# A streaming-encoder layer on eight cores: ScalarE keeps the last scan state one step later, the last head's steps lie over two chunks, and VectorE does the pooling that GpSimd did

## The chip, the cores and the metric

The kernel runs on the 8 cores of one Trainium2 chip, each with its own engines: TensorE (PE) for matmuls, VectorE (DVE), ScalarE (ACT), GpSimd (POOL) and SyncE (SP), which here only issues DMAs. Each core computes 64 of the 512 positions; nothing is exchanged between cores. The metric is the time of one launch in microseconds (us), that of the slowest core.

## The reference, cut to what matters

```python
mod = silu(c) @ ada_w + ada_b                       # six vectors of 2048
h = rms_norm(x, norm_mix_g) * (1 + sc1) + sh1
x_rnn, g_rnn, x_pool, g_br = split(h @ w_in + b_in)  # 2048, 2048, 1024, 4096 wide
xr = causal_dwconv(x_rnn, conv_w, conv_b)            # 4 taps
# RG-LRU, 8 heads of 256 channels
r, i = sigmoid(xr @ wa + ba), sigmoid(xr @ wx + bx)
log_a = 8 * r * log_sigmoid(lam)
a, inp = exp(log_a), sqrt(-expm1(2 * log_a)) * (i * xr)
ya = scan(h[t] = a[t] * h[t-1] + inp[t]) * gelu(g_rnn)
# pooling, groups of 256 channels with windows of 2, 4, 8, 16 positions
pooled = mean over the trailing window of x_pool - x_pool
yb = (pooled @ pool_w + pool_b) * pool_scale
merged = sigmoid(g_a) * (ya @ proj_a) + sigmoid(g_b) * (yb @ proj_b)
x = x + gt1 * (merged @ w_out)
h = rms_norm(x, norm_ffn_g) * (1 + sc2) + sh2
up = causal_dwconv(h @ w_up, ffn_conv_w, ffn_conv_b) # 3 taps, 2 x 5632 wide
x = x + gt2 * ((silu(u_act) * u_lin) @ w_down)
return rms_norm(x, final_g)
```

Everything is float32 in and out.

## The kernel before, in words

**Weights.** All weights stream from HBM once per core, in units of 128 x 2048 float32 (1 MB), 349 units in an order written out in `stream()`. SP issues the loads in that order (L495, on one hardware queue); each goes to a slot of a ring (`raw`, nine slots in the later part, `slots()`) and waits until the unit that held the slot before has been used. A unit is then split into two parts for exact float32 products on PE: ACT copies it to a rounded `w_hi` (`high`, L868; four slots there), DVE subtracts and writes `w_lo` over the raw values (`weight_low`, L1161), and PE runs three matmuls for each pair of operands (L589 to L591 and L595 to L597). `down` weights alone are used unsplit.

**Stages.** First the modulation vectors and the first norm. Then eight *periods*, h = 0 to 7, one for each head: ACT, DVE and PE each have their own written order of steps in a period. The heads work on all 512 positions, everything behind them on the core's own 64 positions (66 or 82 with the overlap). A head's steps are: ACT `z_out`, `seed`; DVE `convolve`; ACT `xr_high`, DVE `xr_low`; PE `lru_gates`; ACT `lru_decay` (sigmoids, tanh, exp, with two loads of a function table); DVE `lru_input`; ACT `lru_square`; DVE `lru_var`; ACT `lru_root`; DVE `lru_rooted`, `lru_scan`; ACT `keep_rec` (L950), which copies the last 66 positions of the scan to `h_rec`. In period h the steps from `lru_decay` on are those of head h - 1.

Behind the heads come the *chunks* `CH`, mostly of four units each: c = 0 is gr0 (inside period 7), c = 1 gr1, c = 2 xp0, c = 3 xp1, then gr2, gr3, gb0 (with the pool weights, `pw`, ahead of its four units), ga0, pb0, pa0 and so on. Inside a chunk k counts the units. The last head's steps stand among the units of c = 1 and c = 2. A product's rows leave PSUM by `rows_out` (ACT), PE transposes them (`turn`, L762), and `after_turn` makes use of them: for xp chunks ACT writes `xp` (L996).

**Pooling.** `windows(j)` on GpSimd masks `xp` (L530), adds shifted copies of it (L537, one to four doublings), multiplies by the inverse count (L541) and subtracts (L543). ACT rounds `pooled` to `pooled_hi` in the middle of the chunk that comes two behind (L1121), waiting for GpSimd, and `pooled_low` on GpSimd (L550) makes the low part. PE's `pool_product` (with `pw`) needs both.

What sets the order is thus the code's own order on each engine, and semaphores between them; SP's order is that of the stream.

## Time and profile before

| | us |
|---|---|
| median of 3 timed runs | 1141.76 (1138.82 to 1142.21) |
| profiled execution, whole | 1145.8 |
| its span on the slowest core (core 4) | 1144.0 |
| spans of the 8 cores | 1118.0 to 1144.0 |
| busy: PE / DVE / ACT / POOL | 1008.5 / 796.2 / 595.0 / 28.2 |
| DMA: moved, mean rate | 369.42 MB, 323 GB/s |

The page's 40 slices have the DMA engines busy to 0.9 or more almost everywhere, with dips in the middle, and PE, DVE and ACT each partly idle. A busy share therefore says little; what counts is where the DMA engines themselves stand idle, and who kept them so. Spans of POOL are rough.

### The profile page before, as it was taken

Reading aid. Unit: us, or ns where it says so; the run is one execution under the profiler, and the core shown is the slowest. Engines: PE = TensorE matmul, PEld = TensorE weight load, DVE = VectorE, ACT = ScalarE, POOL = GpSimd, SP = SyncE. Lnnn points to the kernel's source line nnn. Section 1 sums busy time; section 2 is a strip of 40 time slices with the busy share of each in tenths; the row PEclk is TensorE's granted clock in tenths of the full one; section 3 lists DMA queues with packets and bytes.
Section 4 is the critical chain, followed back from the end, with each engine's and each line's share of the span. In section 5 each row is a group of like instructions: output and inputs, shape, how many; then the busy total and the mean of one; then the engine's idle time right before and its main releaser. Section 6 shows DMA issues by size and latency. Waiting matters only on the chain.

```text
span 1144.0 us, 11188 instructions; the slowest of 8 cores (1118.0 to 1144.0 us)
## 1 busy us (share of the span) xinstructions
PE 1008.5 (88%) x4424; PEld 604.1 (53%) x4424; DVE 796.2 (70%) x731; ACT 595.0 (52%) x542; POOL 28.2 (2%) x38
## 2 busy tenths in 40 slices
PE   4659699999999776879999999999998989888988
PEld 1116367776777433546556545555454445444454
DVE  2554489778778874867998887797576556756572
ACT  2140435653565638666776666674355334544352
POOL 0000000000000000250000000000000000000000
PEclk9759698888899988988999999999998999989989
DMA  9999999888989979998999999999999999999995
GB/s 291 340 343 335 343 329 320 274 281 294 322 271 327 337 271 316 309 327 272 341 344 338 345 341 342 338 343 342 341 338 347 335 345 347 333 346 346 335 341 186
DMA packets 55200, 369.42 MB, mean 323 GB/s; under 512 B 7884, under 2 KB 9836, under 8 KB 11116
## 3 DMA queue, kind: packets, MB, share of 16 engines
q1 hardware_dynamic: 55148, 368.70, 95.7%
q8 instruction: 35, 0.57, 0.2%
q14 instruction: 17, 0.14, 0.1%
HBM read 368.16 MB, written 0.52 MB: 322 GB/s over the span
## 4 chain that ended last, share of the span: by engine, by line
PE 31%; DMA 17%; DVE 6%; ACT 4%; POOL 2%; issue 1%; DVEq 0%; ACTq 0%; POOLq 0%
DMA raw<-w_ua 14%; PE ps L589 9%; PE ps L590 9%; PE ps L591 9%; DVE w_lo L1161 5%; ACT w_hi L868 3%; DMA raw<-w_pa 2%; DMA raw<-w_wo 2%; PE ps L738 2%; POOL win_a L537 1%; PE ps L759 1%; POOL win_b L537 1%; PE ps L754 0%; POOL pooled L543 0%; PE ps L778 0%
## 5 line engine op out<-in xcount | busy, mean ns | idle before, releaser
L1161 DVE TENSOR_TENSOR w_lo<-raw,w_hi 128x2048 fp32r<-128x2048 f32 (+1 forms) x209 | 467.8, 2254 | 125.1 <-ACT w_hi L868 124.5
L868 ACT ACTIVATE w_hi<-raw 128x2048 fp32r<-128x2048 f32 (+1 forms) x209 | 389.4, 1879 | 180.8 <-DMA raw<-w_ua 86.3
L590 PE MATMUL ps<-w_hi,h_hi 128*67 128x512 f32 (+2 forms) x704 | 286.2, 407 | 0.0
L591 PE MATMUL ps<-w_lo,h_hi 128*67 128x512 f32 (+2 forms) x704 | 285.4, 405 | 0.0
L589 PE MATMUL ps<-w_hi,h_hi 128*67 128x512 f32 (+1 forms) x480 | 196.3, 409 | 40.5 <-DVE w_lo L1161 40.2
L1175 DVE SCALAR_TENSOR_TENSOR acc<-raw,cact,acc 128x1024 f32<-128x1024 f32 x92 | 118.0, 1283 | 64.5 <-DMA raw<-ada_w 62.8
L591 PEld LDWEIGHTS ps<-w_lo,h_hi 128*67 128x67 f32 (+2 forms) x704 | 100.6, 143 | 69.6 <-issue 8.2
L590 PEld LDWEIGHTS ps<-w_hi,h_hi 128*67 128x67 f32 (+2 forms) x704 | 100.8, 143 | 61.9 <-issue 6.2
L589 PEld LDWEIGHTS ps<-w_hi,h_hi 128*67 128x67 f32 (+1 forms) x480 | 67.8, 141 | 100.6 <-DVE w_lo L1161 58.1
L589 PE MATMUL ps<-w_hi,h_lo 128*66 128x512 f32 (+1 forms) x224 | 93.1, 416 | 31.3 <-DVE w_lo L1161 31.3
L595 PE MATMUL ps<-h_hi,w_lo 128*128 128x512 f32 x256 | 110.7, 432 | 7.2 <-DVE h_lo L1154 3.9
L596 PE MATMUL ps<-h_hi,w_hi 128*128 128x512 f32 x256 | 107.6, 420 | 0.0
L597 PE MATMUL ps<-h_lo,w_hi 128*128 128x512 f32 x256 | 107.5, 420 | 0.0
L614 PE MATMUL ps<-raw,cact 128*32 128x512 f32 x352 | 57.1, 736 | 29.0 <-DMA raw<-ada_w 26.4
L738 PE MATMUL ps<-raw,uf 128*64 128x512 f32 x352 | 80.6, 599 | 0.0
L595 PEld LDWEIGHTS ps<-h_hi,w_lo 128*128 128x128 f32 x256 | 53.4, 209 | 34.0 <-issue 14.3
L874 ACT ACTIVATE sums<-ps 128x512 f32<-128x512 f32 x12 | 7.2, 600 | 107.8 <-PE ps L622 107.8
L589 PEld LDWEIGHTS ps<-w_hi,h_lo 128*66 128x66 f32 (+1 forms) x224 | 32.9, 147 | 57.5 <-DVE w_lo L1161 35.1
L597 PEld LDWEIGHTS ps<-h_lo,w_hi 128*128 128x128 f32 x256 | 53.4, 209 | 11.4
L596 PEld LDWEIGHTS ps<-h_hi,w_hi 128*128 128x128 f32 x256 | 53.7, 210 | 10.2
L1300 DVE TENSOR_TENSOR conv_l<-ps,par_ffn 128x256 f32<-128x256 f32 x11 | 4.7, 425 | 62.6 <-PE ps L759 62.5
L738 PEld LDWEIGHTS ps<-raw,uf 128*64 128x64 f32 x352 | 23.2, 136 | 43.1 <-issue 41.3
(158 smaller groups left out, 821.1 us busy)
## 6 DMA issues: line engine op xcount, KB each, us to landing
raw<-ada_w SPq DMA_DIRECT2D x96, 1024.0 KB, 18.7
raw<-w_ua SPq DMA_DIRECT2D x44, 1024.0 KB, 19.3
raw<-w_ul SPq DMA_DIRECT2D x44, 1024.0 KB, 20.7
raw<-w_dn SPq DMA_DIRECT2D x43, 1024.0 KB, 19.1
raw<-w_x SPq DMA_DIRECT2D x16, 1024.0 KB, 15.6
raw<-w_gr SPq DMA_DIRECT2D x16, 1024.0 KB, 11.8
raw<-w_gb SPq DMA_DIRECT2D x16, 1024.0 KB, 13.7
raw<-w_ga SPq DMA_DIRECT2D x16, 1024.0 KB, 14.4
```

Source lines behind the costliest of these rows:

```text
L537: own.done(pool.tensor_tensor(dst[:, :, first:], src[:, :, first:], src[:, :, first - step:POOLED - step], ALU.add))
L589: pe.matmul(out, a_lo, b_hi, start=start, stop=False)
L590: pe.matmul(out, a_hi, b_hi, start=False, stop=False)
L591: return pe.matmul(out, a_hi, b_lo, start=False, stop=stop)
L595: pe.matmul(out, w_l, b_hi, start=start, stop=False)
L596: pe.matmul(out, w_h, b_hi, start=False, stop=False)
L597: return pe.matmul(out, w_h, b_lo, start=False, stop=stop)
L614: mm = pe.matmul(ps[j * TILE:(j + 1) * TILE, ada_bank(i)], small["cact"][:, t:t + 1].broadcast_to([P, TILE]), w[:, j * MC:(j + 1) * MC], s ...
L738: mm = pe.matmul(ps[half, DOWN_BANK + n], uf[:, g % 2, t], down_weights(key, t), start=g == 0 and t < 2, stop=g == GROUPS - 1 and t >= QT - 2)
L868: act.activation(hi, full, ACT.Copy).then_inc(hi_made, 1)
L1161: v.tensor_tensor(lo, full, hi.bitcast(F32), ALU.subtract).then_inc(lo_made, 1)
L1175: v.scalar_tensor_tensor(s, w, c, s, ALU.mult, ALU.add).then_inc(mac, 1)
```

## The change

ACT: `keep_rec(h - 2)` now stands ahead of `lru_decay(h - 1)` in period h, in place of `keep_rec(h - 1)` at the period's end. Behind the heads `keep_rec(6)`, the last `keep_sums`, `rows_out(gr0)` and `lru_decay(7)` stand together behind the second unit of gr1 (before: `keep_sums` and `lru_decay` behind the first unit), `lru_square(7)` one unit later, `lru_root(7)` one unit later. DVE: `lru_input(7)`, `lru_var(7)`, `lru_rooted(7)` and `lru_scan(7)` each stand one unit later. GpSimd's `windows` moves to DVE, behind the first unit of the chunk two behind each xp chunk (gr2 and gr3), and the four low parts to DVE behind the last unit of gr3.

```diff
@@ gpsimd
-            own = Count(pool_step)
-            def windows(j):
...
-            def pooled_low(j):
...
-            pool.wait_ge(consts_in, 16)
-            for j in range(2):
-                windows(j)
-                pooled_low(j)
@@ scalar, periods
                 if h:
                     high(keys[0])
                     keep_sums(EARLY + h - 1)
+                    if h > 1:
+                        keep_rec(h - 2)
                     lru_decay(h - 1)
...
                 if 0 < h < HEADS - 1:
                     lru_root(h - 1)
-                if h:
-                    keep_rec(h - 1)
             high(keys[3])
@@ scalar, chunks
-                    if c == 1 and k == 0:
+                    if c == 1 and k == 1:
+                        keep_rec(HEADS - 2)
                         keep_sums(len(BLOCKS) - 1)
+                        rows_out(before)
                         lru_decay(HEADS - 1)
-                    if c == 1 and k == 1:
-                        rows_out(before)
-                    if c == 1 and k == 2:
+                    if c == 1 and k == 3:
                         lru_square(HEADS - 1)
-                    if c == 2 and k == 0:
+                    if c == 2 and k == 1:
                         lru_root(HEADS - 1)
@@ vector, new functions
+            def windows(j):
+
+                ts = slice(QT * j, QT * (j + 1))
+                if j == 0:
+                    v.wait_ge(consts_in, 16)
+                v.wait_ge(xp_made, j + 1)
+                step(v.tensor_tensor(xp[:, ts], xp[:, ts], each(const[:, MASK_AT:MASK_AT + POOLED], QT), ALU.mult))
+                for g in (2 * j, 2 * j + 1):
+                    gs = slice(2 * g, 2 * g + 2)
+                    src, width, bufs = xp[:, gs], 1, (win_a, win_b)
+                    for r in range(g + 1):
+                        dst, first = bufs[r % 2], 2 * width - 1
+                        step(v.tensor_tensor(dst[:, :, first:], src[:, :, first:], src[:, :, first - width:POOLED - width],
+                                             ALU.add))
+                        src, width = dst, 2 * width
+                    step(v.tensor_tensor(pooled[:, gs], src[:, :, POOLED - EXT:], each(inv_count(g), 2), ALU.mult))
+                    v.tensor_tensor(pooled[:, gs], pooled[:, gs], xp[:, gs, POOLED - EXT:], ALU.subtract
+                                    ).then_inc(pooled_made, 1)
+
+            def windows_low():
+                for g in range(len(WINDOWS)):
...
@@ vector, chunks
-                    if c == 1 and k == 1:
+                    if c == 1 and k == 2:
                         lru_input(HEADS - 1)
-                    if c == 1 and k == 3:
+                        modulation(len(BLOCKS) - 1)
+                    if c == 2 and k == 0:
                         lru_var(HEADS - 1)
-                        modulation(len(BLOCKS) - 1)
-                    if c == 2 and k == 1:
+                    if c == 2 and k == 2:
                         lru_rooted(HEADS - 1)
                         lru_scan(HEADS - 1)
...
+                    if k == 0 and CH[c - 2][0] == "xp" and c >= 2:
+                        windows(CH[c - 2][1])
+                    if k == 3 and chunk == ("gr", NQ - 1):
+                        windows_low()
```

The lines of the changed kernel lie 33 lower behind GpSimd's block (ACT's `high` is L835 there, DVE's `weight_low` L1128), so the order of an engine is shown before and after apart. ACT, from head 6's `xr_high` to the last head's `lru_square` (w_hi is `high`, h_rec `keep_rec`, sums `keep_sums`, rows `rows_out`), before:

```order
L946 ACT_TABLE_LOAD
L946 ACTIVATE var<-var 128x1024
L868 ACTIVATE w_hi<-raw 128x2048
L950 ACTIVATE h_rec<-var 128x132
L868 ACTIVATE w_hi<-raw 128x2048 x2
L874 ACTIVATE sums<-ps 128x512
L922 ACT_TABLE_LOAD
L922 ACTIVATE decay<-ps,par 128x512 x2
```

and now:

```order
L913 ACT_TABLE_LOAD
L913 ACTIVATE var<-var 128x1024
L835 ACTIVATE w_hi<-raw 128x2048 x4
L917 ACTIVATE h_rec<-var 128x132
L841 ACTIVATE sums<-ps 128x512
L938 ACTIVATE rows<-ps 66x512
L889 ACT_TABLE_LOAD
L889 ACTIVATE decay<-ps,par 128x512 x2
```

Three more roundings stand ahead of the copy of the scan, and one more unit (gr1's second) ahead of the long decay step.

DVE at the same place, from head 6's scan on (w_lo is `weight_low`, inp<-inp,xr `lru_input`, var<-xr,var `lru_var`, inp<-inp,var `lru_rooted`), before:

```order
L1259 SCALAR_TENSOR_TENSOR var<-decay,inp 128x512 x2
L1161 TENSOR_TENSOR w_lo<-raw,w_hi 128x2048 x3
L1240 TENSOR_TENSOR inp<-inp,xr 128x1024
L1161 TENSOR_TENSOR w_lo<-raw,w_hi 128x2048 x2
L1246 SCALAR_TENSOR_TENSOR var<-xr,var 128x1024
L1186 TENSOR_TENSOR mod<-ps,par 128x8
L1322 TENSOR_TENSOR hi_f<-hi_f,h_rec 128x4x66
L1161 TENSOR_TENSOR w_lo<-raw,w_hi 128x2048 x2
L1351 TENSOR_TENSOR h_hi<-hi_f,h_hi 128x4x66
L1251 TENSOR_TENSOR inp<-inp,var 128x1024
```

and now:

```order
L1226 SCALAR_TENSOR_TENSOR var<-decay,inp 128x512 x2
L1128 TENSOR_TENSOR w_lo<-raw,w_hi 128x2048 x4
L1207 TENSOR_TENSOR inp<-inp,xr 128x1024
L1153 TENSOR_TENSOR mod<-ps,par 128x8
L1128 TENSOR_TENSOR w_lo<-raw,w_hi 128x2048
L1289 TENSOR_TENSOR hi_f<-hi_f,h_rec 128x4x66
L1128 TENSOR_TENSOR w_lo<-raw,w_hi 128x2048
L1213 SCALAR_TENSOR_TENSOR var<-xr,var 128x1024
L1128 TENSOR_TENSOR w_lo<-raw,w_hi 128x2048
L1318 TENSOR_TENSOR h_hi<-hi_f,h_hi 128x4x66
L1128 TENSOR_TENSOR w_lo<-raw,w_hi 128x2048
L1218 TENSOR_TENSOR inp<-inp,var 128x1024
```

Each of the last head's steps stands one w_lo further down.

DVE around the pooling (hi_f and h_hi are the gated scan of gr1's channels and its low part), before, where ten w_lo in a row have nothing between them:

```order
L1322 TENSOR_TENSOR hi_f<-hi_f,h_rec 128x4x66
L1161 TENSOR_TENSOR w_lo<-raw,w_hi 128x2048 x2
L1351 TENSOR_TENSOR h_hi<-hi_f,h_hi 128x4x66
L1161 TENSOR_TENSOR w_lo<-raw,w_hi 128x2048 x10
L1322 TENSOR_TENSOR hi_f<-hi_f,h_rec 128x4x66
```

and now, from xp1's last two units and gr2's first to the beginning of the second pooling step:

```order
L1128 TENSOR_TENSOR w_lo<-raw,w_hi 128x2048 x3
L1326 TENSOR_TENSOR xp<-xp,const 128x328
L1332 TENSOR_TENSOR win_a<-xp 128x2x81
L1335 TENSOR_TENSOR pooled<-win_a,const 128x132
L1336 TENSOR_TENSOR pooled<-pooled,xp 128x132
L1332 TENSOR_TENSOR win_a<-xp 128x2x81
L1332 TENSOR_TENSOR win_b<-win_a 128x2x79
L1335 TENSOR_TENSOR pooled<-win_b,const 128x132
L1336 TENSOR_TENSOR pooled<-pooled,xp 128x132
L1128 TENSOR_TENSOR w_lo<-raw,w_hi 128x2048 x4
L1326 TENSOR_TENSOR xp<-xp,const 128x328
```

Eight small instructions stand ahead of the w_lo of gr2's second unit; twelve more stand ahead of gr3's second, and four behind gr3's last.

## Rows read from the trace of the kernel before

**Rows 1.** Cores: span, mean granted TensorE clock.
```profile
core 0: 1118.0 us, clock 0.942
core 4: 1144.0 us, clock 0.913
```
**Rows 2.** Stretches of core 4: length, busy (instructions), granted clock, DMA share, GB/s.
```profile
core 4: us, PE busy (x) PEld busy (x) DVE busy (x) ACT busy (x) POOL busy (x), PEclk, DMA share, GB/s
420.00:430.00 10.00, 7.21 (x28) 3.31 (x29) 4.49 (x2) 2.95 (x4) 0.00 (x0) 0.83 0.36 129
430.00:510.00 80.00, 59.26 (x255) 36.06 (x254) 51.69 (x31) 58.66 (x67) 24.49 (x24) 0.91 0.99 320
510.00:530.00 20.00, 20.00 (x91) 14.54 (x91) 12.30 (x16) 9.58 (x12) 0.00 (x0) 0.70 0.71 259
640.00:1120.00 480.00, 437.87 (x1953) 241.64 (x1953) 332.21 (x295) 249.94 (x173) 0.00 (x0) 0.97 1.00 341
```
**Rows 3.** The heads' stretch: core 0, then core 4.
```profile
160.00:340.00 180.00, 178.21 (x856) 129.61 (x855) 158.89 (x154) 110.00 (x129) 0.00 (x0) 1.00 1.00 335
...
160.00:340.00 180.00, 178.21 (x749) 130.55 (x748) 143.27 (x138) 98.98 (x114) 0.00 (x0) 0.84 0.91 294
```
**Rows 4.** ACT in order of time, core 4: start, duration, [idle before <-releaser].
```profile
418.30 0.31 ACT L950 ACTIVATE h_rec<-var 128x132 f32<-128x132 f32 x1 [9.23 <-DVE var L1259]
...
429.25 0.60 ACT L874 ACTIVATE sums<-ps 128x512 f32<-128x512 f32 x1 [7.03 <-PE ps L622]
...
437.35 1.89 ACT L868 ACTIVATE w_hi<-raw 128x2048 fp32r<-128x2048 f32 x1
```
**Rows 5.** ACT's waits, 340 to 530 us: total, times, longest.
```profile
ACT h_rec L950 <- DVE var L1259: 30.7, 4, 10.1
ACT pooled_hi L1121 <- POOL pooled L543: 12.0, 3, 4.8
```
**Rows 6.** DVE in order of time, core 4.
```profile
420.45 4.49 DVE L1161 TENSOR_TENSOR w_lo<-raw,w_hi 128x2048 fp32r<-128x2048 f32 x2 [2.18 <-ACT w_hi L868]
439.27 2.29 DVE L1161 TENSOR_TENSOR w_lo<-raw,w_hi 128x2048 fp32r<-128x2048 f32 x1 [14.34 <-ACT w_hi L868]
441.48 1.22 DVE L1240 TENSOR_TENSOR inp<-inp,xr 128x1024 f32<-128x1024 f32 x1
...
459.16 0.18 DVE L1256 TENSOR_TENSOR decay<-decay,const 128x14 f32<-128x14 f32 x1
...
466.02 0.43 DVE L1322 TENSOR_TENSOR hi_f<-hi_f,h_rec 128x264 f32<-128x264 f32 x1
...
507.41 2.29 DVE L1161 TENSOR_TENSOR w_lo<-raw,w_hi 128x2048 fp32r<-128x2048 f32 x1 [6.64 <-ACT w_hi L868]
```
**Rows 7.** PE in order of time, core 4.
```profile
441.62 0.69 PE L589 MATMUL ps<-w_hi,h_lo 128*66 128x512 f32 x1 [9.51 <-DVE w_lo L1161]
...
476.55 0.45 PE L762 MATMUL ps<-ident,rows 82*128 82x82 f32 x4
...
509.76 0.69 PE L589 MATMUL ps<-w_hi,h_lo 128*66 128x512 f32 x1 [5.07 <-DVE w_lo L1161]
```
**Rows 8.** The chain that ended last: start, its share of one matmul, what.
```profile
444.45 0.43 PE ps L589
...
472.62 0.23 PE ps L589
```
**Rows 9.** GpSimd in order of time, core 4.
```profile
479.08 0.46 POOL L537 TENSOR_TENSOR win_a<-xp 128x162 f32<-128x162 f32 x1
...
482.51 2.50 POOL L537 TENSOR_TENSOR win_a<-xp 128x162 f32<-128x162 f32 x1
```
**Rows 10.** SP's DMA issues in order of time, core 4.
```profile
418.63 9.09 SPq L495 DMA_DIRECT2D raw<-w_gr  x2
...
522.15 4.77 SPq L495 DMA_DIRECT2D raw<-w_pb  x2
529.59 0.33 SPq L495 DMA_DIRECT2D raw<-w_pa  x1
```

More of the change, by code:

```diff
@@ L482, in build @@
         var3, std3, out_made = sem("var3"), sem("std3"), sem("out_made")
-        dve_step, pool_step = sem("dve_step"), sem("pool_step")
+        dve_step = sem("dve_step")
         block = ctx.enter_context(nc.Block())
@@ L523, in _ @@
         def _(pool):
-            own = Count(pool_step)
-            def windows(j):
-                ts = slice(QT * j, QT * (j + 1))
-                pool.wait_ge(xp_made, j + 1)
-                own.done(pool.tensor_tensor(xp[:, ts], xp[:, ts], each(const[:, MASK_AT:MASK_AT + POOLED], QT), ALU.mult))
-                own.wait(pool)
-                for g in (2 * j, 2 * j + 1):
-                    gs = slice(2 * g, 2 * g + 2)
-                    src, step, bufs = xp[:, gs], 1, (win_a, win_b)
-                    for r in range(g + 1):
-                        dst, first = bufs[r % 2], 2 * step - 1
-                        own.done(pool.tensor_tensor(dst[:, :, first:], src[:, :, first:],
-                                                    src[:, :, first - step:POOLED - step], ALU.add))
-                        own.wait(pool)
-                        src, step = dst, 2 * step
-                    own.done(pool.tensor_tensor(pooled[:, gs], src[:, :, POOLED - EXT:], each(inv_count(g), 2), ALU.mult))
-                    own.wait(pool)
-                    last = pool.tensor_tensor(pooled[:, gs], pooled[:, gs], xp[:, gs, POOLED - EXT:], ALU.subtract)
-                    last.then_inc(pooled_made, 1)
-            def pooled_low(j):
-                for g in (2 * j, 2 * j + 1):
-                    gs = slice(2 * g, 2 * g + 2)
-                    pool.wait_ge(pooled_hi_made, g + 1)
-                    pool.tensor_tensor(pooled_lo[:, gs], pooled[:, gs], pooled_hi[:, gs].bitcast(F32), ALU.subtract
-                                       ).then_inc(pooled_lo_made, 1)
             pool.memset(ones[:], 1.0).then_inc(const_ready, 1)
@@ L1116, in _ @@
                         after_turn(before)
-                    if k == 2 and CH[c - 2][0] == "xp":
+                    if k == 2 and CH[c - 2][0] == "xp" and c >= 2:
                         for g in (2 * CH[c - 2][1], 2 * CH[c - 2][1] + 1):
@@ L1351, in later @@
                     v.tensor_tensor(ya_lo[:, ts], gelu[:, ts], ya_hi[:, ts].bitcast(F32), ALU.subtract).then_inc(ya_lo_made, 1)
+            def windows(j):
[17 more added lines that the diff above has]
+                for g in range(len(WINDOWS)):
+                    gs = slice(2 * g, 2 * g + 2)
+                    v.wait_ge(pooled_hi_made, g + 1)
+                    v.tensor_tensor(pooled_lo[:, gs], pooled[:, gs], pooled_hi[:, gs].bitcast(F32), ALU.subtract
+                                    ).then_inc(pooled_lo_made, 1)
             def pool_out():
```

## The prediction

> **What bounds the kernel now.** I read the spans of the cores first: core 4 sets the time, 26 us behind core 0, at a lower mean clock [rows 1]. Then a table of stretches, for its DMA column. From 640 to 1120 us the DMA engines of core 4 are busy to 1.00 at 341 GB/s, while PE, DVE and ACT all have idle time [rows 2]. There the end is set by the moment at which the stream of weights goes on without a gap, and by nothing that an engine does. So the change can only gain what the DMA engines stand idle ahead of that. Around the last head and the pooling that is: 420 to 430 us, share 0.36, so 6.4 us; 430 to 510, 0.99, so 0.8; 510 to 530, 0.71, so 5.8 [rows 2]. Together 13.0 us, the most that this change can give on core 4. In the heads (160 to 340 us) core 4 loses DMA time too, share 0.91, but there PE is busy for 178.2 of 180 us at a granted clock of 0.84; core 0, at 1.00, has PE equally busy by the record and its DMA share is 1.00 [rows 3]. That loss is PE's, of a slower clock, and no copy on ACT mends it.
>
> Why the DMA engines stop is read from SP's issues, then up the waits. A load waits for PE to finish the unit in its slot. SP issues gr1's third unit at 418.63 and its fourth at 427.4 (the pair lasts 9.09 us, the last 0.33 of it the second issue) [rows 10]: the slot's last holder is gr0's fourth unit. That one waited for w_lo at 420.45, this for w_hi on ACT, and ACT had stood 9.23 us in `keep_rec(6)` until the scan of head 6 ended at 418.30 [rows 4, 6]. Behind it ACT waits 7.03 us for the last modulation sum, runs `lru_decay(7)`, and only at 437.35 comes to gr1's second unit; DVE idles 14.34 us and PE 9.51 us for it [rows 4, 6, 7]. Then pooling: ACT waits 12.0 us for GpSimd in three waits, with the roundings of gr2's and gr3's fourth units queued behind, so that DVE idles 6.64 us and PE 5.07 us up to 509.76 [rows 5 to 7]. PE's lateness there is what the stream feels 510 to 530: pb0's loads, which follow the pool product and gb0's first unit, start at 522.15, and pa0's first at 529.59 [rows 10].
>
> **The change part by part.**
>
> *Copies of the scan in periods 1 to 6.* The wait goes from ACT (four such, with the last two heads', are 30.7 us [rows 5]). The instruction is the same 0.31 us [rows 4], now ahead of the decay, which waited for the same scan anyway. It hides under PE's full stretch [rows 3]: worth 0. If that cover is absent (core 0), the stream covers it.
>
> *The last head's first half.* ACT no longer stands between gr0's third and fourth w_hi, so DVE starts the fourth w_lo when its scan ends, 418.3 instead of 420.45, and PE, after a pause of 2 instead of 4 us, finishes that unit at about 424 instead of 427.4. A unit is 12 matmuls on PE: 2.8 us at 0.23 each, 5.2 at 0.43 each, the two paces of the chain [rows 8]; I took between. The idle stretch of the DMA engines shrinks from 6.4 to some 3 us. Three roundings now run ahead of the wait, so gr1's first two units are ready, and PE does them back to back (to about 432) instead of pausing 9.51 us.
>
> The long step moves on to gr1's third unit: last modulation sum on ACT at 426 instead of 429.25 (PE's lead), 0.6 for it, 0.6 for gr0's rows, then from there to the end of the decay 7.5 us as before (429.85 to 437.35 [rows 4]), w_hi 1.9, w_lo 2.2 [rows 6]: PE starts gr1's third unit at 439. Before, it started gr1's second at 441.6 and so the third near 448 (a unit at 5.2, the reduction and a transpose). PE leads by 9 us. The rest of head 7 is now spread over later units. `lru_rooted` and the two scans (1.2 + 0.2 + 2.3 us) stand ahead of xp0's fourth w_lo instead of its third: by adding up w_hi and w_lo in the new order I get that w_lo done at 460, PE waiting some 3 us for it, and xp0's transpose at 470.3 instead of 476.55 [rows 7]. The lead is 6.3.
>
> *Pooling.* The trace has no such instruction on DVE. Its near ones: 14 elements 0.18, 264 elements 0.43, 1024 elements 1.22 us [rows 6]. Interpolated, 132 cost 0.30, 162 0.33, 328 0.50. `windows(0)` is one of 328, three near 160, four of 132: 2.7, with the steps between 3.0. `windows(1)` is twelve: 3.9, with steps 4.5. The low parts are four of 132: 1.2. In sum 24 instructions and 8.7 us. The ends: all at 0.18, 4.3 us; all at 0.43, with a semaphore step of 0.1 behind each, 12.7. I take 8.7, since 132 to 328 elements lie at the 264 row. On GpSimd the same work took 24.5 us [rows 2], since an add of 162 elements took 0.46 us alone and 2.50 beside a w_lo [rows 9].
>
> The Trainium skill ("SBUF — State Buffer", who interferes with whom) has the reason as an exclusive lock: a VectorE instruction with two SBUF inputs and a GpSimd one that reads SBUF cannot run together. By that rule the two GpSimd durations agree with the trace. A rule that speaks against the change stands in "VectorE: DVE Perf Modes" (the TRN2 errata section): SBUF operations pay a fixed cost each, so many small tiles are dear; its formula for float32, (N + 151) / 0.96 ns, would make the 24 instructions 7.7 us, estimated from that page, near my sum without its gaps, of which half is fixed cost.
>
> What lies on the path of these 8.7: gr2's first w_hi ends at 473.3, its w_lo at 475.5, `windows(0)` at 478.5. ACT waits 1 us for it; gr2's second w_lo ends at 480.7, PE would take it at 478.7 and stalls 2. At gr3 w_lo ends at 490.4, `windows(1)` at 494.9, ACT waits 2.3, PE stalls 3.5 for gr3's second w_lo (497.1) and does it partly at the slow pace, to 501.5. The third and fourth follow without a stall; the low parts (1.2) lie beside PE. PE ends gr3 at 507.4, where before it only started the fourth unit at 509.76 and ended near 515. The pool product takes 7 us as before, to 514.3.
>
> *Sum.* pb0's loads then start at 514.3 instead of 522.15, 7.8 us earlier, and pa0's first at 521.8 instead of 529.6, also 7.8. Behind it PE needs 2.8 us for a unit and the stream 3.05 (1.05 MB at 341 GB/s), so the stream has no further gap and the end moves by the same. Check from the other side: idle of 13.0, of which 3 stay at 421 to 424 and 2 remain in front of pb0 and pb1: 8. I take 7.8. The profiled execution, 1145.8, would be 1138.0. It lies 4.0 above the median of the timed runs, 1141.76, which becomes 1134.0.
>
> **Rivals.**
>
> *The whole gap closes* (chance 0.12). PE leads enough that the DMA engines never pause from 395 on: gain 11 to 13.0, time 1130. For: my stalls of 2 and 3.5 us rest on w_lo and the small instructions running back to back, and PE's slow pace behind a pause may not come. Against: gr0's fourth unit still waits for DVE's scan, so about 3 us of idle stay.
>
> *Something else is late* (0.14, no change). DVE becomes the engine that all wait for: from gr0's fourth unit to gr3's fourth it has 17 w_lo of 2.2 us, 5 of the last head's steps and now 8.7 us more. If its small instructions cost the upper end (12.7) and the scan's later place delays `xp` more than the 3 us I gave, the lead at the pool product is 1 to 3 instead of 7.8: 1140. Against: DVE idled 28 us between 430 and 510 (51.69 of 80 busy [rows 2]).
>
> *PE's clock* (0.06, slower). From 510 to 530 the granted clock was 0.70 [rows 2], behind a pause of 5.07 us. With two shorter pauses at gr2 and gr3, and small matmuls of the pool product behind them, it could stay at the lower of its levels (1.2 instead of 2.4 GHz) from gr2's second unit to gb0. A unit costs 2.4 us more at that pace (5.2 against 2.8 [rows 8]). The lead of 7.8 is gone from the fourth such unit on; with five, 12.0 are lost, 4.2 slower: 1146. Against: PE's longest pauses (9.51 and 5.07 us before [rows 7]) get shorter, and rows show full pace again some 4 us after each.
>
> *It doesn't do what it says.* If ACT still stalls because gr1's second load (issued just ahead of 418.6's) lands late, only the pooling half counts; that is within "smaller gain" below.
>
> **How the numbers follow.** Forecast as worked out, gain 5 to 11: 0.60. Whole gap: 0.12. Smaller gain, 3.4 to 5, from one half alone: 0.08. No change: 0.14. Slower: 0.06. A measurement of this kernel tells about 0.3%, 3.4 us, from no change. So faster 0.80, within 0.14, slower 0.06. The range goes from 1128 (13.0 gained, and 0.8 of spread) to 1141 (the cost's upper end on both pooling steps and the scan's delay).
>
> **What would show it.** In the profile after: ACT's wait ahead of `h_rec` gone or under 1 us at heads 1 to 6; DMA share of the stretch 420 to 430 at 0.6 to 0.8; ACT's rounding of gr1's second unit ahead of the last sums, near 419, and of its third near 435; xp0's transpose near 470; 24 small DVE instructions of 0.30 to 0.50 us, 7.5 to 9 us in all; ACT's waits for `pooled` 12.0 down to about 3; pb0's first load near 514, pa0's near 522; DMA share 1.00 from there on. Wrong would be: a share under 1.00 behind 540; the idle time moved to ga0 instead of gone; small DVE instructions of 0.6 us or more; PE at 0.43 per matmul all through gr2 and gr3. A core other than 4 or 5 as the slowest would mean that the heads' slower clock, not this change, moved the time.

## The result, and the profile after

The changed kernel takes 1135.2 us (median of 8 runs, 1133.86 to 1163.38), the kernel before 1142.45 in the same series (8 runs, 1138.82 to 1144.47): a ratio of 0.9939, with a 95% interval of 0.9923 to 0.9956; the 1163.38 is one execution in which a die ran at a lower clock, and the ratio leaves it out. That is 7.0 us faster (5.0 to 8.8), against 7.8 forecast; the predicted 1134.0 lies 1.2 us from the median. Its profiled execution took 1134.38 us. The page of it, for the slowest core, now core 6:

```profile
span 1132.6 us, 11188 instructions; the slowest of 8 cores (1112.5 to 1132.6 us)
PE 1021.3 (90%) x4424; PEld 610.5 (54%) x4424; DVE 800.5 (71%) x755; ACT 594.3 (52%) x542; POOL 3.7 (0%) x14
...
DMA packets 55200, 369.42 MB, mean 326 GB/s; under 512 B 7884, under 2 KB 9836, under 8 KB 11116
```

The work is the same: as many instructions, as many bytes. GpSimd's 28.2 us became 3.7, DVE has 24 instructions more, and the DMA engines reach 326 GB/s on average where they had 323. The spans of the cores, with their granted clock (compare [rows 1]):

```profile
core 0: 1119.0 us, clock 0.911
...
core 4: 1115.3 us, clock 0.915
...
core 6: 1132.6 us, clock 0.894
```

Core 4 was 1144.0 us at 0.913 and is 1115.3 at 0.915. No reading of the change makes 28 us, and core 0, at a lower clock than before, did not get shorter (1118.0 to 1119.0). So the spans of two executions must be taken apart before anything is put down to the change. The tool is the ledger of idle DMA time that the prediction used: length of a stretch times one minus its DMA share, here for core 6 of after (columns: stretch, length; PE, PE loads, DVE, ACT, POOL busy; granted clock; DMA share; GB/s):

```profile
160.00:380.00 220.00, 218.41 (x984) 157.64 (x984) 185.11 (x179) 124.26 (x142) 0.00 (x0) 0.92 0.95 318
380.00:440.00 60.00, 43.49 (x176) 24.35 (x173) 41.82 (x34) 41.75 (x46) 0.00 (x0) 0.81 0.92 309
440.00:540.00 100.00, 93.29 (x395) 57.91 (x394) 84.96 (x79) 68.77 (x71) 0.00 (x0) 0.86 0.98 326
540.00:800.00 260.00, 253.34 (x1089) 149.73 (x1088) 207.31 (x157) 165.00 (x114) 0.00 (x0) 0.91 0.98 334
...
540.00:640.00 100.00, 100.00 (x413) 59.41 (x412) 81.12 (x48) 64.08 (x40) 0.00 (x0) 0.89 1.00 340
```

Idle time of the DMA engines, in us, by the same four stretches:

| | 160-380 | 380-440 | 440-540 | 540-800 | sum |
|---|---|---|---|---|---|
| before, core 4 | 17.6 | 6.6 | 7.0 | 0 | 31.2 |
| after, core 6 | 11.0 | 4.8 | 2.0 | 5.2 | 23.0 |

The two middle columns are the change: 13.6 became 6.8. The first column is the heads, where core 4 had a granted clock of 0.84 [rows 3] and core 6 has 0.92: no code of the change is felt there, as the experiment on the heads' copies will show. The last column is new, and the prediction had named it as a sign of error; it is taken up below. Of the 11.4 us between the profiled spans the change thus explains 6.8, and the comparison of timed runs, 7.0 us, is the figure to keep. The four columns together explain 8.2. The rest can lie in the rate: by bytes the heads' stretch is worth more than its idle time, 318 against 300 GB/s over 220 us, some 4.0 MB or 11.6 us at 341 GB/s.

The timeline of ACT on core 6, at the last head (start, length, instruction, in brackets idle time before it and who ended it), beside [rows 4]:

```profile
407.17 1.92 ACT L835 ACTIVATE w_hi<-raw 128x2048 fp32r<-128x2048 f32 x1 [8.67 <-DMA raw<-w_gr]
409.86 1.91 ACT L835 ACTIVATE w_hi<-raw 128x2048 fp32r<-128x2048 f32 x1 [0.78 <-DMA raw<-w_gr]
412.37 1.91 ACT L835 ACTIVATE w_hi<-raw 128x2048 fp32r<-128x2048 f32 x1 [0.60 <-DMA raw<-w_gr]
414.19 0.30 ACT L917 ACTIVATE h_rec<-var 128x132 f32<-128x132 f32 x1
417.66 0.60 ACT L841 ACTIVATE sums<-ps 128x512 f32<-128x512 f32 x1 [3.18 <-PE ps L589]
...
426.24 3.69 ACT L835 ACTIVATE w_hi<-raw 128x2048 fp32r<-128x2048 f32 x2
```

Before, `h_rec` stood ahead of gr0's fourth rounding, with 9.23 us of waiting. Now three roundings run first and `h_rec` waits for nothing. The 8.67 us ahead of the first of them are a wait for that unit's own load; before, any such wait lay hidden inside the copy's. The long wait of DVE and PE has moved one unit on, from gr1's second to its third, and the pooling stands on DVE (core 6 again):

```profile
406.72 2.34 DVE L1226 TENSOR_TENSOR_SCAN var<-decay,inp 128x512 f32<-128x512 f32 x2
409.12 2.29 DVE L1128 TENSOR_TENSOR w_lo<-raw,w_hi 128x2048 fp32r<-128x2048 f32 x1
...
428.17 2.29 DVE L1128 TENSOR_TENSOR w_lo<-raw,w_hi 128x2048 fp32r<-128x2048 f32 x1 [11.56 <-ACT w_hi L835]
...
466.94 0.49 DVE L1326 TENSOR_TENSOR xp<-xp,const 128x328 f32<-128x328 f32 x1
...
469.42 0.29 DVE L1336 TENSOR_TENSOR pooled<-pooled,xp 128x132 f32<-128x132 f32 x1
...
480.33 0.49 DVE L1326 TENSOR_TENSOR xp<-xp,const 128x328 f32<-128x328 f32 x1
...
484.42 6.69 DVE L1128 TENSOR_TENSOR w_lo<-raw,w_hi 128x2048 fp32r<-128x2048 f32 x3
491.02 0.91 DVE L1343 TENSOR_TENSOR pooled_lo<-pooled,pooled_hi 128x132 fp32r<-128x132 f32 x4
```

`windows(0)` is 466.94 to 469.71, 2.8 us; `windows(1)` 480.33 to 484.42, 4.1; the low parts 0.9: together 7.8. What ACT waited for between 160 and 540 us (us in total, times, longest), first on core 4 before, where the waits for GpSimd were 12.0 in three [rows 5], then on core 6 after:

```profile
ACT h_rec L950 <- DVE var L1259: 67.5, 8, 10.1
...
ACT h_rec L917 <- DVE var L1226: 3.7, 1, 3.7
ACT pooled_hi L1088 <- DVE pooled L1336: 2.8, 3, 1.6
```

The two kernels' slowest cores are at other points of time, so events are compared from the end of head 6's scan (418.3 on core 4 before, 409.06 on core 6 after):

| us behind head 6's scan | before | predicted | after |
|---|---|---|---|
| gr1's third w_hi starts | | 16.4 | 17.2 |
| gr1's third unit starts on PE | | 20.7 | 21.5 |
| xp0 is transposed | 58.3 | 52.0 | 52.4 |
| pb0's loads are issued | 103.9 | 96.0 | 94.9 |
| pa0's loads are issued | 111.3 | 103.5 | 102.0 |

The rows of core 6 behind the last four lines, PE's first (with its waits for w_lo at gr1's third unit, at gr2 and at gr3), then SP's issues (compare [rows 7, 10]):

```profile
430.51 0.69 PE L556 MATMUL ps<-w_hi,h_lo 128*66 128x512 f32 x1 [6.12 <-DVE w_lo L1128]
...
461.42 0.45 PE L729 MATMUL ps<-ident,rows 82*128 82x82 f32 x4
...
471.97 0.45 PE L556 MATMUL ps<-w_hi,h_lo 128*66 128x512 f32 x1 [0.80 <-DVE w_lo L1128]
...
486.75 0.69 PE L556 MATMUL ps<-w_hi,h_lo 128*66 128x512 f32 x1 [2.77 <-DVE w_lo L1128]
...
503.96 4.38 SPq L495 DMA_DIRECT2D raw<-w_pb  x2
511.05 9.44 SPq L495 DMA_DIRECT2D raw<-w_pa  x4
```

### The profile page after: what moved, and what is told of

Its sections match the earlier page's. It is cut to its first block, busy times and chain, and to the rows that moved or that the text cites. A ratio compares the mean times of both kernels' runs of the same rounds, so it can differ in the third digit from the quotient of the medians.

```text
span 1132.6 us, 11188 instructions; the slowest of 8 cores (1112.5 to 1132.6 us)
## 1 busy us (share of the span) xinstructions
PE 1021.3 (90%) x4424; PEld 610.5 (54%) x4424; DVE 800.5 (71%) x755; ACT 594.3 (52%) x542; POOL 3.7 (0%) x14
## 2 busy tenths in 40 slices
DMA packets 55200, 369.42 MB, mean 326 GB/s; under 512 B 7884, under 2 KB 9836, under 8 KB 11116
## 4 chain that ended last, share of the span: by engine, by line
PE 43%; DMA 9%; DVE 6%; ACT 3%; issue 2%; DVEq 0%; ACTq 0%
PE ps L556 13%; PE ps L557 12%; PE ps L558 12%; DMA raw<-w_ua 9%; DVE w_lo L1128 4%; PE ps L705 3%; ACT w_hi L835 2%; PE ps L726 1%; PE ps L721 0%; PE ps L745 0%; PE ps L729 0%; DVE tap L1267 0%; PE ps L564 0%; PE ps L563 0%; DVE win_a L1332 0%
## 5 line engine op out<-in xcount | busy, mean ns | idle before, releaser
L1128 DVE TENSOR_TENSOR w_lo<-raw,w_hi 128x2048 fp32r<-128x2048 f32 (+1 forms) x209 | 464.9, 2247 | 92.2 <-ACT w_hi L835 91.7
L835 ACT ACTIVATE w_hi<-raw 128x2048 fp32r<-128x2048 f32 (+1 forms) x209 | 389.0, 1879 | 180.5 <-DMA raw<-w_ua 60.2
L558 PE MATMUL ps<-w_lo,h_hi 128*67 128x512 f32 (+2 forms) x704 | 293.6, 417 | 0.0
L557 PE MATMUL ps<-w_hi,h_hi 128*67 128x512 f32 (+2 forms) x704 | 293.6, 417 | 0.0
L556 PE MATMUL ps<-w_hi,h_hi 128*67 128x512 f32 (+1 forms) x480 | 200.5, 418 | 28.8 <-DVE w_lo L1128 28.5
L558 PEld LDWEIGHTS ps<-w_lo,h_hi 128*67 128x67 f32 (+2 forms) x704 | 104.2, 148 | 72.3 <-issue 6.4
L557 PEld LDWEIGHTS ps<-w_hi,h_hi 128*67 128x67 f32 (+2 forms) x704 | 105.0, 149 | 65.5 <-issue 5.4
L562 PE MATMUL ps<-h_hi,w_lo 128*128 128x512 f32 x256 | 107.5, 420 | 8.6 <-DVE h_lo L1121 4.8
L556 PE MATMUL ps<-w_hi,h_lo 128*66 128x512 f32 (+1 forms) x224 | 97.2, 434 | 19.4 <-DVE w_lo L1128 19.4
L564 PE MATMUL ps<-h_lo,w_hi 128*128 128x512 f32 x256 | 104.5, 408 | 0.0
L563 PE MATMUL ps<-h_hi,w_hi 128*128 128x512 f32 x256 | 104.5, 408 | 0.0
```

Source lines behind the costliest of these rows:

```text
L556: pe.matmul(out, a_lo, b_hi, start=start, stop=False)
L557: pe.matmul(out, a_hi, b_hi, start=False, stop=False)
L558: return pe.matmul(out, a_hi, b_lo, start=False, stop=stop)
L562: pe.matmul(out, w_l, b_hi, start=start, stop=False)
L563: pe.matmul(out, w_h, b_hi, start=False, stop=False)
L564: return pe.matmul(out, w_h, b_lo, start=False, stop=stop)
```

## The experiments

The question was not whether the change gains, but which of its parts does, and whether the prediction's reasons hold. Twelve kernels ran in three groups, each group on one chip beside the kernel before. The ratios have intervals of some 0.4%, about 4 us, too wide for steps of 1 to 3 us. Two finer measures stand beside them. One is the span of a core, averaged over all those cores in all executions whose mean granted clock was 0.93 or more (34 to 79 cores a kernel, 109 to 157 for before). Its standard error is 0.3 to 0.6 us with the cores taken as independent, and 0.4 to 0.8 by the means of the executions, as the cores of one execution are not quite independent. The other is the ledger of idle DMA time in one profile of each kernel, averaged over its 8 cores; for before it is the profile of the first series.

| kernel | ratio to before | span of a core, us against before | DMA idle 380-440 | 440-540 |
|---|---|---|---|---|
| before | 1 | 1136.2, 1136.1, 1136.4 by group | 6.1 | 7.5 |
| changed | 0.9932 (0.9908 to 0.9955) | -7.4 | 4.1 | 1.3 |
| orders alone | 0.9946 (0.9920 to 0.9971) | -7.3 | 4.5 | 2.6 |
| pooling alone | 0.9975 (0.9957 to 0.9994) | -2.4 | 7.0 | 3.8 |
| head 6's copy alone | 0.9973 (0.9947 to 1.0000) | -3.7 | 3.5 | 5.6 |
| periods' copies alone | 0.9987 (0.9967 to 1.0007) | +0.2 | 6.8 | 5.4 |
| changed, windows twice | 0.9997 (0.9974 to 1.0020) | +0.8 | 3.5 | 11.6 |
| changed, other slots | 0.9910 (0.9885 to 0.9935) | -8.6 | 1.3 | 3.6 |
| orders and other slots | 0.9924 (0.9898 to 0.9951) | -6.8 | 1.1 | 5.1 |
| before, other slots | 1.0015 (0.9988 to 1.0042) | 0.0 | 6.1 | 7.6 |
| changed, windows first | 0.9936 (0.9915 to 0.9957) | -8.6 | 3.5 | 0.5 |
| all of them | 0.9925 (0.9904 to 0.9945) | -10.2 | 0.2 | 3.6 |
| all, fewer instructions | 0.9918 (0.9902 to 0.9933) | -10.3 | 0.5 | 1.4 |

The two idle columns add up to 13.6 us for before; each kernel's sum lies below that by its gain in the third column (or above it by its loss), within 1.7 us, in all twelve. That is the main finding: the time of this kernel follows the idle time of the DMA engines between 380 and 540 us. The ledger is no finer than that: the last two kernels, alike but for 0.5 us of DVE work by the estimate ahead of the run, and equal in span, differ by 2.0 us in it.

**The change again, in a second series.** No edit.

> The changed kernel itself, once more beside its parts. Theory A (the two halves each close their own gap of the weight stream: 420 to 430 us and 510 to 530 us): 6 to 8 us under the kernel before, ratio 0.993 to 0.995. Theory B (the faster middle costs TensorE clock later): the granted clock of 540 to 640 us is again 0.86 to 0.89 on all cores, against 1.00 in the kernel before, and the DMA engines again pause some 5 us between 640 and 800. Theory C (that clock was a matter of the execution, not of the kernel): the clock of 540 to 640 is 1.00 in this execution.

Measured: 0.9932, median 1136.38 us. The stretches of core 2:

```profile
440.00:540.00 100.00, 91.87 (x413) 57.34 (x414) 85.73 (x77) 69.28 (x68) 0.00 (x0) 0.95 0.99 327
540.00:800.00 260.00, 248.12 (x1127) 143.85 (x1127) 206.71 (x162) 163.80 (x114) 0.00 (x0) 0.99 1.00 337
```

Behind 540 the clock is 0.99 and the share 1.00; in the first profile of the same kernel it was 0.91 and 0.98 on core 6, and the eight cores were idle there for 4.2 us on average. PE's full stretch from 540 to 640 had run at 0.86 to 0.89 on all of them. So the late pause goes with the lower clock of the first series, with PE late behind it, and is not a gap which the change moves wherever it runs. That clock was not one execution's: in all eight timed executions of the changed kernel there no core had a mean above 0.919, where the groups of the experiments mostly have 0.93 to 0.95. Of the kernel before, that series has only one profile with its clocks, at 0.913 to 0.943. Whether the change costs clock under the first series' conditions is therefore open; in the second series it doesn't.

**The two halves.** Pooling alone takes the new `windows` and low parts on DVE, with the orders of before:

```diff
@@ vector, chunks
+                    if k == 0 and CH[c - 2][0] == "xp" and c >= 2:
+                        windows(CH[c - 2][1])
+                    if k == 3 and chunk == ("gr", NQ - 1):
+                        windows_low()
```

> Pooling and low parts on VectorE; ScalarE's and VectorE's orders of the last head as before. Theory A: the gap at 420 to 430 stays (share near 0.4 on the slowest core), the one at 510 to 530 shrinks by 4 to 5 us: ratio 0.996 to 0.998. Rival D (pooling is the only part that counts, since whoever is early at the last head waits at the pooling again): the whole gain, ratio 0.993 to 0.995. Theory B: the clock behind 540 lies between the two kernels.

Orders alone is the changed kernel without those lines, and with the pooling on GpSimd as before:

> ScalarE's and VectorE's new orders, pooling and low parts on GpSimd as before. Theory A: gap at 420 to 430 shrinks to about 3 us, the one behind the pooling stays near 6: 3 to 4 us gained, ratio 0.996 to 0.998. Rival D: the stream is ahead by the ring's nine units at most, so what is gained at 420 is lost again at 520, where the pool product comes no more than 2 us earlier: ratio 0.998 to 1.000.

Measured: -2.4 us a core for the pooling, -7.3 for the orders, and -7.4 for both; by ratios 0.9975, 0.9946, 0.9932. Theory A's figure for the orders, 3 to 4 us, was half of what they gave. First core 2 with the pooling alone, its stretches and ACT's waits for the scans:

```profile
380.00:440.00 60.00, 39.32 (x157) 21.85 (x158) 37.82 (x30) 36.98 (x39) 0.00 (x0) 0.80 0.91 301
440.00:540.00 100.00, 90.65 (x404) 57.25 (x403) 86.16 (x79) 70.00 (x71) 0.00 (x0) 0.93 0.96 316
...
ACT h_rec L917 <- DVE var L1226: 71.9, 8, 10.5
```

Then core 0 with the orders alone, and ACT's waits for GpSimd:

```profile
440.00:540.00 100.00, 91.62 (x411) 56.49 (x411) 81.19 (x54) 70.07 (x69) 24.51 (x24) 0.95 0.99 329
...
ACT pooled_hi L1122 <- POOL pooled L543: 11.4, 3, 4.5
```

The halves don't add up, and the ledger says why. Each closes a part of the same idle time from 440 to 540: the pooling alone takes it from 7.5 to 3.8, the orders alone to 2.6, both to 1.3. The traces show where. In us, as means of the 8 cores:

| | from head 6's scan to pb0's first load | PE's waits for w_lo at gr2 and gr3 |
|---|---|---|
| before | 103.2 | 7.0 |
| pooling alone | 100.7 | 5.0 |
| orders alone | 97.1 | 6.3 |
| changed, second series | 94.0 | 5.0 |
| changed, windows twice | 104.1 | 12.2 |

At pb0 the leads of the engines do add up: 2.5 and 6.1 alone, 9.2 together. The time doesn't follow the last of it: 2.4 and 7.3 alone, 7.4 together, since the stream has little idle time left that a further lead could close. And the pooling's part was small from the start. ACT waited 12.0 us for GpSimd, but only 7.0 us of waiting reached PE, and the pooling on DVE still costs PE 5.0, as its rows stand ahead of the next w_lo. ACT still waits 11.4 us for GpSimd in the orders' kernel, and PE waits there only 1.3 us more than with the pooling on DVE. So the pooling is worth 1.3 us of idle time once the orders are changed, and between nothing and 3 us in time; the runs don't settle it more closely.

**Head 6's copy alone.** One call is moved in the kernel before:

```diff
@@ scalar, periods
-                if h:
+                if 0 < h < HEADS - 1:
                     keep_rec(h - 1)
@@ scalar, chunks
                     if c == 1 and k == 0:
+                        keep_rec(HEADS - 2)
                         keep_sums(len(BLOCKS) - 1)
```

> The kernel before with one edit: head 6's copy of the scan stands behind the rounding of gr1's first unit instead of between gr0's third and fourth. Theory A: ScalarE's wait of 9.2 us is gone, gr0's fourth low part starts when the scan ends, 2.2 us earlier, and with it gr1's fourth load: 2 to 3 us gained, ratio 0.997 to 0.998. Rival: the long decay still stands ahead of gr1's second unit, so the lead is only 2 us and is lost in the wait for it: ratio 0.999 to 1.000.

Measured: 0.9973, -3.7 us a core, and the idle time is 3.5 and 5.6. This one call gives about half of all that the change gives. ACT gains little waiting time by it, as 7 to 8 us of waiting for the load of gr0's fourth unit come to light in its place. What is gained is order: on core 0 the scan ends at 402.6, and

```profile
410.06 0.60 ACT L874 ACTIVATE sums<-ps 128x512 f32<-128x512 f32 x1 [3.95 <-PE ps L622]
...
418.16 1.89 ACT L868 ACTIVATE w_hi<-raw 128x2048 fp32r<-128x2048 f32 x1
```

so that gr1's second rounding starts 15.5 us behind the scan, where it was 19.1 on core 4 before (437.35 [rows 4]); over the 8 cores it is 15.9 against 19.4, and these 3.5 us are the size of the gain. The other half of the orders' gain (to -7.3) is the spreading of the last head's steps; it shows from 440 on, 5.6 to 2.6.

**The copies in the periods alone.** The orders behind the heads stay as before:

```diff
@@ scalar, periods
                     keep_sums(EARLY + h - 1)
+                    if h > 1:
+                        keep_rec(h - 2)
                     lru_decay(h - 1)
...
-                if h:
+                if h == HEADS - 1:
                     keep_rec(h - 1)
```

> The kernel before with the copies of the scan in periods 1 to 6 alone moved ahead of the next decay; head 6's copy, the last head and the pooling as before. Theory A: no difference, ratio 0.999 to 1.001, though ScalarE's waits of 9 to 10 us a head are gone. Rival (the earlier z_out on ScalarE lets the heads run ahead): 1 to 3 us gained, ratio 0.997 to 0.999.

Measured: 0.9987, +0.2 us a core. ACT's waits for the scans on core 4 between 160 and 540 us:

```profile
ACT h_rec L950 <- DVE var L1261: 12.0, 2, 9.8
```

The waits for scans inside the heads are gone (two are left, the last two heads', of the eight that the kernel with the pooling alone has), and no time is gained. These copies are worth nothing, as costed.

**DVE doubled.** Each `windows` is run twice, which leaves the result as it is, since the mask is 0 or 1 and the second turn starts from the masked `xp`:

```diff
@@ vector, windows
+                for turn in range(2):
                     step(v.tensor_tensor(xp[:, ts], xp[:, ts], each(const[:, MASK_AT:MASK_AT + POOLED], QT), ALU.mult))
...
```

> The changed kernel with both pooling steps done twice over on VectorE (the second time with the same result): 20 small instructions and 7.5 us more. If VectorE is on the path there in full, 7.5 us slower than the changed kernel: ratio 1.000. By the prediction's own steps PE stalls 2 and 3.5 us for single pooling, so all 7.5 fall on PE, but the stream feels only what passes its lead, 5 to 7 us: 0.998 to 1.000. If VectorE's idle time hides it (28 us between 430 and 510 before), 0 to 2 us: 0.993 to 0.995.

Measured: the added work is 7.3 us (`windows(0)` holds DVE for 5.6 us instead of 2.7, `windows(1)` for 8.4 instead of 4.1), and a core's span is 8.2 us longer than the changed kernel's, each taken against before in its own group, with an error of about 1; the whole gain is gone (0.9997). The stretch on core 0:

```profile
440.00:540.00 100.00, 83.43 (x365) 52.10 (x364) 82.83 (x94) 62.60 (x66) 0.00 (x0) 0.90 0.88 294
```

and pieces of its timelines, of PE, ACT and DVE:

```profile
468.65 0.69 PE L556 MATMUL ps<-w_hi,h_lo 128*66 128x512 f32 x1 [4.73 <-DVE w_lo L1128]
...
490.15 0.69 PE L556 MATMUL ps<-w_hi,h_lo 128*66 128x512 f32 x1 [7.51 <-DVE w_lo L1128]
...
474.36 0.99 ACT L963 ACTIVATE xp<-ps,par 128x82 f32<-128x82 f32 x4 [5.82 <-PE ps L729]
...
477.18 2.29 DVE L1128 TENSOR_TENSOR w_lo<-raw,w_hi 128x2048 fp32r<-128x2048 f32 x1 [4.18 <-ACT w_hi L835]
479.39 0.49 DVE L1327 TENSOR_TENSOR xp<-xp,const 128x328 f32<-128x328 f32 x1
...
487.81 6.69 DVE L1128 TENSOR_TENSOR w_lo<-raw,w_hi 128x2048 fp32r<-128x2048 f32 x3
```

DVE is idle for 17 of these 100 us, and still every microsecond put on it at this place is paid in full. The work reaches PE as it is: PE's two waits for w_lo, 5.0 us in the changed kernel, are 12.2 us here, 7.2 more for 7.3 of work. And the idle time goes round the chain: PE, held for 4.73 us at gr2, transposes xp1 late, ACT waits 5.82 us for that with its next roundings queued behind, and DVE waits 4.18 us for one of these. Then `windows(1)` holds DVE from 479.39 to 487.81, and PE waits 7.51 us. The idle time lies behind waits of the same chain and can't take the work.

**Where the first gap's rest comes from.** In the second series the changed kernel still has 4.1 us of idle time before 440. Weight slots are taken in a ring, and in this ring gr1's loads wait for units of gr0 that PE reaches late. Another order of the ring:

```diff
+LATE_RING = (5, 0, 6, 2, 1, 3, 7, 8, 4)
...
-            turns["late"], turns["hi"] = turns["ada"] % len(ADA_SLOTS), 0
+            turns["late"], turns["hi"] = 0, 0
...
-            slot = pick(range(LATE_HI), "late")
+            slot = pick(LATE_RING, "late")
```

> The changed kernel, with the nine slots of the later ring taken in the order in which their holders are done with (5, 0, 6, 2, 1, 3, 7, 8, 4 instead of 5, 6, 7, 8, 0, 1, 2, 3, 4), so that gr1's loads no longer wait for PE's units of gr0. Theory A (what is left of the first gap, 2.4 to 6.6 us between 380 and 440 on the eight cores, is this wait): it goes to under 1 us, the end comes 3 to 4 us earlier than in the changed kernel, ratio 0.989 to 0.991. Rival: the stream comes up against the nine slots a little later instead and pauses there, gain 0 to 1 us: ratio 0.992 to 0.993.

Measured, on the changed kernel: 0.9910, -8.6 us a core, 1.2 better than without (error about 1), where 3 to 4 were expected. Core 3:

```profile
380.00:440.00 60.00, 44.39 (x188) 25.02 (x188) 44.85 (x35) 38.96 (x40) 0.00 (x0) 0.88 0.98 331
440.00:540.00 100.00, 92.86 (x412) 57.59 (x413) 86.38 (x77) 69.94 (x69) 0.00 (x0) 0.93 0.98 323
```

The issue of gr1's last load on core 5, first in the changed kernel, then with the other ring, and under each ACT's wait for the load of gr0's fourth unit:

```profile
404.92 0.33 SPq L495 DMA_DIRECT2D raw<-w_gr  x1
...
397.61 1.92 ACT L835 ACTIVATE w_hi<-raw 128x2048 fp32r<-128x2048 f32 x1 [7.05 <-DMA raw<-w_gr]
...
392.77 0.33 SPq L496 DMA_DIRECT2D raw<-w_gr  x1
...
399.53 1.92 ACT L836 ACTIVATE w_hi<-raw 128x2048 fp32r<-128x2048 f32 x1 [7.39 <-DMA raw<-w_gr]
```

gr1's last load goes out 12 us earlier, and ACT's wait for gr0's fourth load stays. So the rest of the first gap was gr1's loads waiting for their slots, and not that load. The first gap closes (4.1 to 1.3 us on average), and 2.4 of these 2.8 us come back as idle time behind 440 (1.3 to 3.6): the stream arrives earlier at a point where PE is not earlier.

The same ring with the pooling on GpSimd:

> The same order of slots with the new orders on ScalarE and VectorE, but pooling and low parts on GpSimd. Theory E (GpSimd's pooling costs the stream little as long as the stream is behind): now that the stream is ahead it costs 3 to 4 us more than on VectorE: ratio 0.992 to 0.994. Rival (pooling's place matters no more than 1 to 2 us whatever the stream does): ratio 0.990 to 0.992.

Measured: 0.9924, -6.8 us, idle 1.1 and 5.1. Here nothing is left of the ring's gain (the orders alone had -7.3). Beside the kernel above it gives the pooling a worth of 1.8 us by spans, with an error of about 1, nearer to the rival's 1 to 2 than to the 3 to 4 of the theory.

And the ring on the kernel before:

> The kernel before with only the order of slots changed. If the first gap of the stream is the wait for PE's units of gr0 and nothing else, it closes here too, although ScalarE still stands in its wait for the scan: gap of 380 to 440 down from 5 to 9 us to 0 to 2. But no engine is earlier, so the stream then waits at the pooling for the same units as before: the gap of 440 to 540 grows from 7 to 12 or more and the time stays, ratio 0.998 to 1.000. Rival (each gap counts for itself): 5 us gained, ratio 0.995 to 0.996.

Measured: 1.0015, 0.0 us, idle 6.1 and 7.6, the same as before. Core 5, where it is widest:

```profile
380.00:440.00 60.00, 39.77 (x147) 22.05 (x148) 37.69 (x29) 34.60 (x37) 0.00 (x0) 0.72 0.85 286
```

The expectation that the ring would close the first gap in this kernel too was wrong. A load can only go out early if its slot's last unit is through, and here PE is itself held, by ACT's wait in `keep_rec(6)`. On this core gr1's loads do go out early, by 396, and now it is xp0's and xp1's whose issues are drawn out, seven over 32 us from 401.34 on. The two causes of the gap stand in a row: the order on ACT has to be mended first, and the ring pays only behind it.

**Two ways on.** `windows` ahead of the chunk's first w_lo instead of behind it:

```diff
                 for k, key in enumerate(keys):
+                    if k == 0 and CH[c - 2][0] == "xp" and c >= 2:
+                        windows(CH[c - 2][1])
                     weight_low(key)
```

> The changed kernel with one edit: each pooling step on VectorE stands ahead of the low part of its chunk's first unit, where VectorE waited 2 us for ScalarE's rounding, instead of behind it. If VectorE is on the path there in full (as pooling done twice said), the waits of 2.0 and 1.8 us are used and the gaps of 440 to 540 (0 to 2 us) go: ratio 0.990 to 0.992. Rival: these gaps are already so small that only 0 to 1 us comes through, the rest stays as the stream's first gap: 0.992 to 0.993.

Measured: 0.9936, -8.6 us a core, idle 3.5 and 0.5. By spans 1.2 us better than the changed kernel (error about 1), by ratios the same. pb0's first load comes 89.9 us behind the scan, 4.1 earlier than in the changed kernel, so here too most of a further lead brings no time. With the ring as well, and `lru_decay(7)` one unit later:

> Changed kernel with the new order of slots, the pooling steps ahead of the chunks' first low parts, and the last head's decay behind the rounding of gr1's third unit instead of ahead of it (PE waited 6.1 us for that unit). With slots alone the first gap was closed and 2 to 7 us were left at 440 to 540; the two orders take some 3.5 us and 2 us off the path of the engines there: these gaps under 2 us, ratio 0.987 to 0.989. Rival (the decay moved on only moves the wait on to gr1's fourth unit): 0.989 to 0.991.

Measured: 0.9925, -10.2 us a core, idle 0.2 and 3.6. By the middle of the ratio less came than either theory expected (ratios of 0.987 to 0.989 and of 0.989 to 0.991), and the gap behind 440 was not under 2 us. At last, the same with the doublings of the windows shared by both groups of a half (buffers for four tiles, 16 instructions instead of 20):

> The same as e3_all, and the doublings that both groups of a pooling step need done over both at once (16 instructions in place of 20). By the durations seen (0.32 for 162 elements, 0.49 for 328) 0.5 us less on VectorE in all: no difference to e3_all that can be told, ratio within 0.001 of it.

Measured: 0.9918, median 1131.81, -10.3 us a core; core 4:

```profile
380.00:440.00 60.00, 46.02 (x187) 26.39 (x188) 46.83 (x38) 42.02 (x43) 0.00 (x0) 0.83 0.99 332
440.00:540.00 100.00, 95.33 (x432) 59.23 (x431) 87.89 (x76) 72.67 (x72) 0.00 (x0) 0.95 0.99 327
```

Of 13.6 us of idle time 1.9 are left in this profile, 3.9 in that of its near twin. By spans these two beat the changed kernel by some 3 us; by ratios no two of the six best can be told apart (0.9910 to 0.9936, with intervals that overlap). They ran in three groups on three chips, and the ratio is to before in the same group.

## Why the prediction came out, point by point

*The bound.* Right, and it carried the rest. The end is set by the moment at which the stream of weights goes on without a gap, and twelve kernels follow the idle time between 380 and 540 us. Its size was right too: 13.0 us predicted as the most that could be had, 13.6 by the average over the cores. 5 us were to be left, 3 in the first gap and 2 in front of pb0; the two profiles of the changed kernel have 5.1 and 5.3.

*Periods' copies at 0.* Right: +0.2 us alone.

*The last head's half.* The times came within 0.8 us up to xp0's transpose. The first gap was to shrink from 6.4 to some 3 us; it was 4.1 on average in the second profile of the changed kernel and 2.9 in the first. The reason given for the rest was half of it: gr0's fourth unit was to wait for DVE's scan. On core 6 of after the rounding of that unit ended at 409.09 and the scan at 409.06, so the unit's own load and the scan were late to the same 0.1 us, and an earlier scan alone would have brought next to nothing. That the rest was gr1's loads waiting for this unit's slot is what the ring on the changed kernel shows.

*Pooling on DVE.* 2.8, 4.1 and 0.9 us against 3.0, 4.5 and 1.2: 7.8 for a forecast of 8.7. The 264-element row was the right neighbour. The four low parts, independent of each other, took 0.91 us together, 0.23 apiece, where I had 0.30. ACT's wait was to be about 3 and is 2.8. The formula of the Trainium skill ("VectorE: DVE Perf Modes", the TRN2 errata section), worked out ahead as 7.7 us, agrees with the 7.8 us of this trace.

*The stalls and pb0.* PE's stall of some 3 us for xp0's fourth unit was 2.80. Those at gr2 and gr3, forecast as 2 and 3.5, were 0.80 and 2.77, and 1.8 and 3.2 on most cores of the second profile. So pb0's loads came 94.9 us behind the scan for 96.0 predicted, pa0's 102.0 for 103.5.

*How the gain falls on the parts.* The leads were right, the rival built on them failed. By the prediction's own leads, 6.3 of the 7.8 us were there at xp0's transpose and the pooling brought the other 1.5. Measured, the orders give 7.3 us alone and the pooling 2.4 alone, 0.1 to 1.8 behind the orders. But the rival of a smaller gain had one half alone at 3.4 to 5 us, and both halves lie outside that: it priced a half as if each owned one gap, while both work on the second.

*The rival that DVE becomes the bound.* It did not come true, but the argument against it was false. "DVE idled 28 us between 430 and 510" was taken as room; the doubled windows show that 7.3 us more at that place cost some 8. The pooling gained because PE's waits for it fell from 7.0 to 5.0 us, not because DVE had time to spare. At that price the upper bound of 12.7 us would have cost an estimated 5.5 us more than the 7.8 did, which is more than the pooling brings. That the first 7.8 us cost as much each as the next 7.3 is not shown; no run left them out with the rest in place.

*The rival of PE's clock.* Did not come as described. From 440 to 540 the clock was 0.95 on core 2 in the second profile. In the first it was 0.86, but the stretch behind, with PE full for 100 us, was as low (0.89), which pauses at gr2 and gr3 can't explain. One reading in it was short: full pace was said to be back some 4 us behind each long pause. On core 4 before, the whole unit behind each of the two pauses, all twelve matmuls from 441.62 and from 509.76 on, runs at the pace of 0.43 us, and full pace comes only with what follows it.

*What was to show it wrong.* Two of these signs appeared, a share under 1.00 behind 540 and a slowest core other than 4 or 5. Read as written, they would have spoken against the step "no gap behind" and for the heads' clock as the mover. The repeat had the gain, 0.9932 against 0.9939, with a share of 0.99 or more behind 540. Its slowest core was again neither 4 nor 5, but 0, 1, 3 or 6 by execution, so that this sign tells nothing. A sign read from one series has to be seen in a second.

## What to carry to other kernels

Where a stream of loads sets the end, keep a ledger of its idle time by stretches over all cores, and price an edit by what it closes there: two edits that close the same gap don't add up. On an engine that works in order, a copy that waits for another engine belongs behind all that is ready without that wait; one such call was half of this gain. An engine's idle share is no room for more work while its idle time lies behind waits of the same chain: double the added work once and see what it costs.

## What the runs showed of the hardware

The same bytes streamed at slightly different rates in different series. In stretches with a share of 1.00 the kernel before moved 341 GB/s in the first series [rows 2], and the kernels of the experiments, on three chips, 335 to 339 (337 in the row of core 2 above); over 369.42 MB that is 1083 against 1096 us at 337. It fits that six of the eight cores before took 1118 to 1124 us in the first series' profile (core 0: 1118.0 [rows 1]) and such cores 1136 on average in the others, though more idle time at other places may be in it as well. That the chip makes the difference is likely and not shown. Spans are to be compared within one series.

The granted clock of TensorE was 0.86 to 0.89 on all eight cores between 540 and 640 us in the first series' profile of the changed kernel, and 1.00 there in the second series' profile of the same kernel, with the same instructions ahead. The instructions alone don't answer for it. In the first, 4.2 us of idle DMA time lay behind 540.

Beside a GpSimd instruction DVE is slower too. Before, three w_lo took 7.31 and 7.38 us while the pooling ran on GpSimd, and 6.69 in the changed kernel.
